# Moving the tiles behind a hand-laid arena from 32 past a multiple of 64 bytes to a multiple of 64

## What was changed

The arena's start is rounded up to 64 bytes rather than 32, and its size no longer holds the bytes between the first free byte and its start.

```diff
+LINE = 64
@@
-        arena_at = -(-nc.sbuf_base // 32) * 32
-        sb("arena", [P, (arena_at - nc.sbuf_base + int(116.25 * KB)) // 4])
+        first_free = -(-nc.sbuf_base // 32) * 32
+        arena_at = -(-first_free // LINE) * LINE
+        sb("arena", [P, (arena_at - first_free + int(116.25 * KB)) // 4])
```

## The computation

```python
x = layer_norm(x, emb_ln_g, emb_ln_b)
proj = x @ w_in[l]                                    # 1024 -> 1736 columns
u_pool, q, c, iq, ik, iw = jnp.split(proj, SPLIT_POINTS, axis=-1)
pooled = causal_multiscale_pool(u_pool)               # windows 2, 4, 8, 16
pool_out = jnp.einsum('bsgc,gcd->bsgd', pooled, pool_w[l]).reshape(B, S, POOL_WIDTH) * pool_scale[l]
q_lat = jnp.einsum('bshd,chd->bshc', q, w_uk[l])
c = rms_norm(c, kv_norm_g[l])
o_lat = dsa_sparse_attention(q_lat, c, iq, ik, iw, rel_bias)   # top 256 of the indexer's scores
attn_out = jnp.einsum('bshc,chd->bshd', o_lat, w_uv[l]).reshape(B, S, ATTN_WIDTH)
mix = jnp.concatenate([pool_out, attn_out], axis=-1) @ w_o[l]
x = layer_norm(ALPHA * x + mix, ln1_g[l], ln1_b[l])
ff = jnp.square(jax.nn.relu(x @ w_up[l])) @ w_down[l]          # 1024 -> 4096 -> 1024
x = layer_norm(ALPHA * x + ff, ln2_g[l], ln2_b[l])
```

## Where the time went without the edit

| | before |
|---|---|
| median of 3 runs | 1216.28 us (1215.42 to 1216.48) |
| span of the profiled execution | 1213.9 us |
| instructions | 16206 |
| TensorE matmuls | busy 1179.2 us, 97% of the span |
| VectorE | 839.5 us, 69% |
| ScalarE | 547.7 us, 45% |
| GpSimd | 521.8 us, 43% |
| DMA | 118.62 MB, mean 98 GB/s |
| granted TensorE clock | 0.998 of full |

### Profiler output for the unedited kernel

One profiled execution on the slowest core, in us unless ns is written; L12 is line 12 of the kernel. 1 busy time (PEld: TensorE's weight loads), 2 busy tenths in 40 slices (PEclk: granted clock), 3 DMA queues, 4 the chain that ended last, 5 costly groups with the idle time before them and its releaser, 6 DMA issues.

```text
span 1213.9 us, 16206 instructions
## 1 busy us (share of the span) xinstructions
PE 1179.2 (97%) x5517; PEld 950.3 (78%) x5517; DVE 839.5 (69%) x1270; ACT 547.7 (45%) x890; POOL 521.8 (43%) x418
## 2 busy tenths in 40 slices
PE   6999999999999999999999999999999999999997
PEld 4777777678888778778788788978888888888886
DVE  6389977878768888888888788868433333342357
ACT  5536543875273343343343376651533433432530
POOL 1237875846256865865965843222003003003002
PEclk9999999999999999999999999999999999999999
DMA  8823521023032342333332200044333323323331
GB/s 235 263 70 122 166 77 53 1 74 109 28 120 89 97 129 91 105 116 103 104 105 103 86 1 1 1 174 104 105 104 87 115 94 87 121 86 94 115 104 69
DMA packets 126852, 118.62 MB, mean 98 GB/s; under 512 B 5773, under 2 KB 99530, under 8 KB 126794
## 3 DMA queue, kind: packets, MB, share of 16 engines
q1 hardware_dynamic: 126794, 117.86, 31.4%
HBM read 107.34 MB, written 10.50 MB: 97 GB/s over the span
## 4 chain that ended last, share of the span: by engine, by line
PE 81%; DVE 8%; POOL 5%; issue 3%; ACT 2%; DMA 1%; POOLq 0%; DVEq 0%; SPq 0%; ACTq 0%
PE g_bank L1765 14%; PE g_bank L1767 14%; PE g_bank L1766 14%; PE wide L1765 10%; PE wide L1767 10%; PE wide L1766 10%; PE g_bank L1940 3%; PE g_bank L1711 2%; POOL wlo L477 2%; POOL rows L898 1%; PE wide L1888 1%; DVE logit L1102 1%; DVE win L651 1%; DVE score L1028 1%; PE wide L1833 1%
## 5 line engine op out<-in xcount | busy, mean ns | idle before, releaser
L477 POOL TENSOR_TENSOR wlo<-wring,whi 128x1024 fp32r<-128x1024 f32 x93 | 228.6, 2458 | 185.9 <-ACT whi L1611 117.2
L1765 PE MATMUL g_bank<-xhi,whi 128*128 128x512 f32 (+1 forms) x736 | 286.9, 390 | 2.1 <-DVE xlo L717 1.5
L1611 ACT ACTIVATE whi<-wring 128x1024 fp32r<-128x1024 f32 x120 | 127.1, 1059 | 356.4 <-PE wide L1767 179.8
L1767 PE MATMUL g_bank<-xhi,wlo 128*128 128x512 f32 (+1 forms) x736 | 283.7, 385 | 0.0
L1766 PE MATMUL g_bank<-xlo,whi 128*128 128x512 f32 (+1 forms) x736 | 283.7, 385 | 0.0
L477 DVE TENSOR_TENSOR wlo<-wring,whi 128x1024 fp32r<-128x1024 f32 x65 | 83.6, 1287 | 193.8 <-ACT whi L1611 192.7
L1765 PE MATMUL wide<-whi,hhi 128*128 128x512 f32 x480 | 190.3, 396 | 0.2
L1766 PE MATMUL wide<-wlo,hhi 128*128 128x512 f32 x480 | 189.6, 395 | 0.0
L1767 PE MATMUL wide<-whi,hlo 128*128 128x512 f32 x480 | 189.6, 395 | 0.0
L1765 PEld LDWEIGHTS g_bank<-xhi,whi 128*128 128x128 f32 x736 | 138.3, 188 | 37.2 <-issue 4.8
L1767 PEld LDWEIGHTS g_bank<-xhi,wlo 128*128 128x128 f32 x736 | 138.3, 188 | 30.5
(11 more groups left out here) (267 smaller groups left out, 1975.1 us busy)
## 6 DMA issues: line engine op xcount, KB each, us to landing
wring<-in_w_up SPq DMA_DIRECT2D x64, 512.0 KB, 4.1
wring<-in_w_down SPq DMA_DIRECT2D x64, 512.0 KB, 3.7
wring<-in_w_in SPq DMA_DIRECT2D x26, 512.0 KB, 4.3
wring<-in_w_o SPq DMA_DIRECT2D x16, 512.0 KB, 4.8
rows<-in_x SPq DMA_DIRECT2D x8, 512.0 KB, 4.8
normalized_rows<-rows SPq DMA_DIRECT2D x8, 512.0 KB, 5.9
rows<-normalized_rows SPq DMA_DIRECT2D x4, 512.0 KB, 5.1
emb_stage<-normalized_rows SPq DMA_DIRECT2D x4, 512.0 KB, 4.7
```

The lines of the kernel that those rows point to most:

```text
L477: eng.tensor_tensor(parts_of(name, lo_tile(name)), parts_of(name, wring[n % 4]), parts_of(name, hi_tile(name)).bitcast(F32), ALU.subtract) ...
L1611: nc.scalar.activation(whi[(R[("mlp", c, 0)] + j) % 2][:, :], wring[(first + j + 2) % 4][:, :], ACT.Copy)\
L1765: nc.tensor.matmul(out_ap, w_hi, m_hi, start=first, stop=False)
L1767: return nc.tensor.matmul(out_ap, w_lo, m_hi, start=False, stop=last)
```

## Expected

TensorE, busy 97% of the span, was taken to bound the kernel. Gains of 4.2 + 6.6 + 0.6 + 9.3 = 20.7 us, less 0.2 for settling, took 1216.3 to 1195.8 us; range 1191 to 1203.

## On the chip

| | before | after |
|---|---|---|
| median of the runs of one session | 1215.85 us (1215.19 to 1216.48) | 1196.07 us (1195.72 to 1196.28) |
| span of the profiled execution | 1213.9 us | 1194.5 us |
| granted TensorE clock | 0.998 | 0.999 |

The account below looks back on a forecast made before the run.

Parts of the forecast that it names:

- The price per matmul: 512-column matmuls with an operand behind the arena: 233.3 ns against 226.6, so 6.7 ns each.
- The cause: Operands behind the arena start 32 bytes past a multiple of 64, costing one extra 64-byte piece, 16 columns, per matmul.
- Place, not remainder: Rival, chance 0.16: the upper memory or something else about these tiles costs the 6.7 ns; time stays 1216.3 us.
- A pace that begins anew with each unit: Rival, chance 0.12: each unit of 24 matmuls starts with eight at 231 ns; gain 15.6 us, time 1200.7.
- GpSimd's split longer: Rival, chance 0.04: GpSimd's subtraction takes 2979 ns on aligned operands, adding 8.3 us in four groups; 1224.6 us.
- By 363 us: Stretches from 12 to 363 us, before the first up/down stage: 4.2 us gained together, bounds 3 and 5.8.
- The first up/down stage: 363 to 692 us, beside the top-k: 9.4 us if TensorE alone set it, taken as 6.6; floor near 1.
- Part (a): First up/down stage: GpSimd's work still takes 22.6 us per group, so 2.6 us more waiting in four groups, leaving 6.8.
- Part (b): First up/down stage's end: VectorE, idle 6.61 us after the top-k, becomes the next limit, so the gain stops at 6.6 us.
- Attention: 702 to 792 us: mostly arena operands, paced by the exchange of three engines; no gain counted.
- Projection: 792 to 822 us, projection with whi: 96 matmuls, 0.6 us gained.
- Second up/down stage: 860 to 1184 us: TensorE's matmuls set the end throughout, so all 1392 count, 9.3 us gained.

Follow-up runs that it names:

- e2: The changed kernel with the arena and everything behind it starting 32 bytes past a multiple of 64: 1196.70 us, ratio 0.9849.
- e1: The changed kernel with 64 bytes more at the arena's end, so everything behind it lies 64 bytes higher: 1212.29 us, ratio 0.9967.
- e3: The kernel before with whi and wlo alone moved up by 32 bytes, to a multiple of 64: 1211.19 us, ratio 0.9965.
- e8: The changed kernel with everything behind the arena 128 bytes higher: 1213.50 us, ratio 0.9981.
- m2_apart2: TensorE alone on zeros, layer left out, 40 matmuls per tile pair at chosen distances: 226.7 ns settled at distance 0, 232.1 to 234.3 at 32 to 160.
- e9: The changed kernel with everything behind the arena 256 bytes higher: 1196.52 us, ratio 0.9844.
- e6: The changed kernel with whi and wlo starting 16 bytes past a multiple of 64, in tiles 16 columns longer: 1213.91 us, ratio 0.9986.
- e7: The changed kernel with two of GpSimd's four additions to rows moved behind the weight split, in the first up/down stage: 1194.19 us, ratio 0.9827.
- e5: The changed kernel with wlo alone moved by 32 bytes: 1214.78 us, ratio 0.9992.
- m1: TensorE alone on zeros, layer left out, tiles 0 to 48 bytes past a multiple of 64: two operands on multiples of 64 ran at the slow pace.
- e10: The kernel with spread additions, plus GpSimd's rescale steps behind two splits and the first w_o split moved into the mask work: 1200.21 us, ratio 0.9875.

## Looking back

### Why the prediction was right or wrong

**The time** came out as forecast, 1196.07 against 1195.8, on the right side and inside the range. The cause that it named is wrong, and so is one step of the sum.

**The price per matmul** is right: 233.3 - 226.7 = 6.6 ns against 6.7.

**The cause** is not the one given. "If one operand, moving or stationary, lies behind the arena", 32 bytes past a multiple of 64, was read as an extra 64-byte piece per row. But e2, with everything 32 past, is fast; e1, e3 and e8, with whi, wlo and the arena all on multiples of 64, are slow. What decides, among tiles that start at multiples of 32, is the distance of the two starts modulo 256 (m2_apart2, e8, e9). The arena's exact size, 119040 bytes, is 465 times 256; so everything behind it now starts where the arena starts, modulo 256. That it is a multiple of 64 did not matter. Here the forecast was lucky: e1 and e8 keep every start on a multiple of 64 as well, so the theory gives them the same gain, and they took 1212.3 and 1213.5 us. The earlier trace rows could not tell these apart: each fast pair in the kernel before had both operands in the arena, each slow one had one behind it, so place, remainder and distance changed together. I had looked at each operand by itself, and not at the pair.

**The rivals.** Place, not remainder: this change never moved a tile to another region, and the far tile of m2_apart2 runs fast, so place is out; the rival's doubt about the remainder was right, though. The Trainium skill ("SBUF — State Buffer", "Specifications (TRN2)") gives 16-byte cachelines. The runs don't agree that the number of these lines sets the pace: a stationary tile 16 bytes on took 233.4 ns in m2_apart2, and in e6, with all starts at multiples of 16, nearly all of the gain was gone. A pace that begins anew with each unit: out, 83 intervals with several changes of unit average 226.7 ns. GpSimd's split longer: out, 2461 ns against 2458.

**By 363 us**: 4.2 us expected, bounds 3 and 5.8; the lead there is 2.7. (The upper bound doesn't follow from its terms: 1.0 + 0.8 + 2.4 + 1.1 is 5.3.) The size of the price was wrong here, because 6.7 ns is the price of a settled series. From 18.5 to 363 us whi and wlo are read in some sixty series, many of three or six matmuls with others in between. Compared matmul by matmul in the two timelines, the first two intervals of a series gained 0 to 1.4 ns, the third to eighth 2 to 5, later ones 5 to 8. Over the 733 intervals between two such matmuls that is 4.5 ns each, 3.3 us, of which 0.5 us lie between 62 and 95 us, where I had counted nothing. The prediction took off 0.2 us for settling "a few times". Another 0.6 us was lost between 95 and 255 us in the other intervals; why was not tried.

**The first up/down stage**: 6.6 expected, 10.3 - 2.7 = 7.6 found. Part (a), GpSimd, is right in kind: the intervals above 0.28 us, seven waits and the intervals behind them, hold 3.1 us over the pace after and 1.7 before, so 1.4 was added and not 2.6. e7, which spreads GpSimd's additions, gives back 1.6 in this stage. Part (b), VectorE as the next limit, failed. It took VectorE's work after the last rounds as fixed. Its start moved 2.6 us earlier with TensorE, and it met GpSimd's operations otherwise: the four masks and latT_lo together got 6.7 us shorter, which makes up the 9.3. I had put such meetings down as an open cost and its "ceiling" alone allowed for a gain; of the four copies the median stayed (1596 ns against 1602). Neither sign of (b), no idle time before qlat_lo and TensorE waiting 2 to 3 us, appeared: idle 5.60 us, TensorE 0.7 in both kernels. And the 6.6 us of the earlier trace rows was not a reserve that could be used up: it ends with qlat_hi, which waits by way of the w_o load for GpSimd's rescale, so it moved along. Without (b) the step says 6.8; with 1.4 for (a) it says 8.0, and 7.6 was found.

**Attention**: nothing expected, 0.7 us lost. For 0.6 of it the traces show a place: VectorE's first masked logits waited 0.89 us for GpSimd's mask, 0.29 before, and TensorE's lead falls from 10.37 to 9.77 us right behind. Why the mask came later was not tried. **Projection**: 0.6 expected, 0.56 found. **Second up/down stage**: 9.3 expected, 9.2 found; this is the only stage where TensorE alone sets the end, and there a count times a price is all that is needed.

**The sum**: 20.5 expected of the span, 1213.9 - 1194.5 = 19.4 found. I had added 2.4 us between span and time, a difference between the profiled execution and a median of others; each run's own difference is 1.8 (1196.28 - 1194.5). The 0.6 us cancelled half of the miss. That the span itself came within 1.1 us is luck in part too: 1.5 us too much by 363 us and 0.7 in attention stand against 1.0 too little in the first up/down stage.

**Left open.** Why the distance matters: no run separates the weight load of the next matmul from the read of the current one. e5 gives a hint, no more. Its timeline shows the load of wlo's weights from 1035.35 us, 0.01 us behind the start of xlo,whi, and the interval that begins there is the longest of the three, 239.3 ns. Why tiles that are both 4 or both 16 past are slow at distance 0, and why one pair of m1, zero/four at distance 132 (4 is no multiple of 32), is fast. Why distance 192 gave two paces in e1 and e3, so that outside of 0 the distance doesn't fix the pace. And 256 columns, which took 113 to 120 ns by no pattern that I found: distance 64 alone gave 113.3 in m1 and 117.8 in m2_apart2.

### What to carry to other kernels

Where TensorE sets the end with matmuls of 512 columns, start the tiles at multiples of 32 bytes at least, look at how far the starts of moving and stationary tiles lie apart modulo 256 bytes, and do so for all the matmuls that alternate: one of three off cost all of it. A price that was read from long series holds for long series only. Read the pace from start to start over some eighty matmuls; two groups that differ by 3% at the same clock are a question about where their operands lie. An idle engine is a reserve only if what ends its idle time does not move with the change: follow the chain behind the wait, queues included, before counting on it (e10 lost 6 us on a store ahead of a load).

### What the runs showed of the hardware

- The pace of fp32r matmuls of 512 columns by 128 depends on where both operands start. At multiples of 32 it is 226.7 ns where the starts are 0 apart modulo 256, in every run, 229.0 or up to 233.3 at 192, and 232.1 to 234.4 at the other distances. Both operands 4 or both 16 past, 0 apart: 233.3 ns. At 384 columns distance 64 gave 174.6 and 173.4 ns, 128 gave 175.9, and 0, 32 and 96 gave 173.4.
- VectorE's masks and latT_lo got longer where they began while a split or a rescale by GpSimd was under way. The same mask took 2.42 us in e10, with emb_stage from 676.93 on beside it, and 0.69 after, where it began at 678.10, behind the split that ended at 677.9. latT_lo took 3.32 us before, beside a split from 685.40 to 688.26, and 1.23 after. A mask in e7 that began at 582.59, 0.02 us ahead of GpSimd's emb_stage, took 0.63 us with that beside it all the time.
- A change of pace settles over some eight matmuls (231 ns each in the earlier trace rows); the runs of m2_apart2 show the same where distance 0 follows a slow pair.
